# Two mixers, one core: the seam between them, with tile 49 split ahead of rows 6 and 7, row 5's affine steps a step sooner and every row turned one step later

## The chip, the core and the metric

The kernel runs on one core of a Trainium2 chip. The metric is the device time in microseconds (us), the median of three executions. A core has TensorE (PE, matrix products and transposes, results in the eight banks of PSUM), VectorE (DVE), ScalarE (ACT) and GpSimd (POOL), each with its own queue of instructions that run in order, and SyncE (SP), which here only issues DMAs. Engines wait for each other through semaphores.

## The reference, cut to what matters

Two layers with a mixer each, and behind them an attention block with a feed-forward part. The change lies at the seam of the two mixers:

```python
for i in range(2):
    y = gdn_mixer(x, ...) if i == 0 else gla_mixer(x, ...)
    x = layer_norm(DEEP_ALPHA * x + y, ln_g[i], ln_b[i])

def gdn_mixer(x, w_in, ..., w_out):     # gla_mixer alike
    p = x @ w_in                        # 1024 tokens, 1024 features in
    ...                                 # a scan over chunks, per head
    return o.reshape(B, T, GDN_VAL) @ w_out
```

The layer norm of a token needs its whole row of `y`: mean and variance, then `(x - mu) * rsqrt(var + eps) * g + b`. Its result, transposed so that features lie on partitions, is what the next mixer's `x @ w_in` takes.

## The kernel before, in words

The 1024 tokens are eight rows of 128 (rows 0 to 7, `y[:, n, :]`). Four groups g = 0 to 3 of the first mixer and two, g = 4 and 5, of the second each project twelve tiles of 128 weight columns, and then run a scan of ten steps n = 0 to 9 (`scan_step`, written once for each engine; `gdn_order` calls it). Step n works on the state of row n, turns row n - 1's output (`turn_out`), and adds row n - 2's product with the output weights (`out_half`, 2 halves of 12 products of 128x512, lines 803 to 805) to `y`.

Products are of float32 values in two parts, a high part (rounded, made by ACT) and a low part (the rest, made by DVE or POOL): hi x hi + lo x hi + hi x lo. `split(u)` makes both parts of weight tile u: ACT line 1338, DVE line 1951 (line 1949 for tile 48, which has 16 columns, twice, of which DVE makes only a small piece); the DVE event is `("pl", u)`. `half(u, b, hf)` (lines 630 to 633) is the projection of tile u for half of the tokens, rows 0 to 3 or 4 to 7: 24 products, 16 for tile 48.

In group 3 the rows of `y` become complete and go through the layer norm of the first mixer, spread over the engines:

- DVE `layer_stats(n - 2)`, lines 2159 and 2162: mean and variance of the row.
- POOL `layer_rstd(n - 2)`, lines 2720 to 2726: four small steps.
- ACT `layer_scale(n - 3)`, line 1458: the row times the scale plus the bias.
- the two affine steps, times `ln_g` and plus `ln_b`, `layer_affine`: POOL for rows 0 to 5 (lines 2730 and 2732), DVE for rows 6 and 7 (lines 2300 and 2302). Their event is `("yn", n)`.
- `norm(n)` on PE (line 835): the row is transposed, 2 x 4 transposes of 128x128 into two PSUM banks; ACT copies the high parts out (line 1495), DVE makes the low parts (line 2168), event `("xnl", n, hf)`. These are the inputs `X[0]`, `X[1]` of the next projections.

The order on each engine is the order in which the code is written. In group 3, rows 0 to 4 are turned at the end of steps 4 to 8. After step 9 PE runs, with tiles 48 and 49 paired: first half of 48, first half of 49, `norm` of rows 5 to 7, second half of 48, second half of 49. DVE's small piece of tile 48 is split in step 8. `place_(ring, event, emptied)` takes the next PSUM bank of a ring and makes PE wait until what was in it has been read. `R["p"]` is the ring of bank pairs 1 and 0 for projections (banks 0 and 1 hold `out_half`'s results too), `R["n"]` that of `norm`. SP stores `y` (`ysp`) after rows 6 and 7 are complete, behind tile 50's load, and issues tile 51's load when tile 50 is split.

Lines on PE, before the first products of tile 48:

```python
got = [place_(R["p"], ("proj", 48), ("low",)), place_(R["p"], ("proj", 49), ("pq", 4, 0))]
for hf in range(2):
    for u, b in zip((48, 49), got):
        run(half(u, b, hf))
    if hf == 0:
        for n in range(5, 8):
            norm(n)
```

Of the kernel before, what the change touches and what calls it, by code (L numbers as in the profile page):

```python
# [166 lines left out]
def program(nc, I, out):  # L167
    ctx = ExitStack()
    with ctx:
# [427 lines left out]
        def pe_program(e):  # L597
# [211 lines left out]
            def scan_step(g, n):  # L809
                if 1 <= n < 8:  # L810
                    with_state(g, n)
                if n >= 2:
                    out_half(g, n - 2, 0, (0, 1, 2))
                if n < 8:
                    new_values(g, n)
                if n >= 2:
                    out_half(g, n - 2, 0, (3,))
                if 1 <= n < 9:
                    turn_out(g, n - 1)
                if n < 8:  # L820
                    state_and_out(g, n)
                if n < 7:
                    turn_keys(g, n + 1)
                if n >= 2:
                    out_half(g, n - 2, 1, range(4))
                if g == 3 and 4 <= n < 9:
                    norm(n - 4)

            def norm(n):
                pe.wait_ge(("yn", n))  # L830
# [142 lines left out]

            for g in (4, 5):
                u0 = 49 + 12 * (g - 4)
                R["p"], R["v"], R["t"], R["f"], R["r"], R["n"] = Ring([1, 0], True), Ring([4]), Ring([5]), Ring([0, 1]), Ring([6, 7]), Ring([2, 3, 4, 5] if g == 5 else [4, 5])
                ring = Ring([6, 7])
                if g == 4:
                    got = [place_(R["p"], ("proj", 48), ("low",)), place_(R["p"], ("proj", 49), ("pq", 4, 0))]
                    for hf in range(2):  # L980
                        for u, b in zip((48, 49), got):
                            run(half(u, b, hf))
                        if hf == 0:
                            for n in range(5, 8):
                                norm(n)
                for n in range(8):
                    b = place_(ring, ("gkm", g, n), ("gkc", g, n))
                    pe.wait_ge(("low",), ("d", "wup"), ("d", "bgk"), ("one",))
                    mm(b[:, 0:256], lowT[0:33, n * 128:(n + 1) * 128], wup[:, (g - 4) * 256:(g - 3) * 256], True, True
                       ).then_inc(*did("gkm", g, n))  # L990
                for i in range(1 if g == 4 else 0, 4):
                    b = place_(R["p"], ("proj", u0 + i), ("pq", g, i))
                    for hf in range(2):
                        run(half(u0 + i, b, hf))
                gla_order(g, values2, tees, scan_step2)
# [325 lines left out]
        def act_program(e):  # L1321
# [147 lines left out]
            def scan_step(g, n):  # L1469
                if 1 <= n < 8:  # L1470
                    ac.wait_ge(("o1", g, n), ("gsq", g, n - 1))
                    for j in range(2):
                        c = slice(j * 256, (j + 1) * 256)
                        i_ = act(o1s[:, c], at("o1", g, n)[:, c], ACT.Copy, scale=v3(eg)[:, n, 2 * g + j:2 * g + j + 1])
                    i_.then_inc(*did("o1e", g, n))
                if n < 8:
                    ac.wait_ge(("vn", g, n), ("o", g, n - 1) if n else None)
                    act(vnew, at("vn", g, n), ACT.Copy).then_inc(*did("vne", g, n))
                if 1 <= n < 9:
                    turned_high(g, n - 1)  # L1480
                if n < 7:
                    turn_keys(g, n + 1)
                if g == 3 and n >= 3:
                    layer_scale(n - 3, "la")
                if n < 8:
                    head_squares(g, n, ob, o1s, pj(tmp16)[:, n, :])
                if g == 3 and 4 <= n < 9:
                    norm(n - 4)
                if n == 8:
                    split(12 * g + 12, ("o", g, 7))  # L1490

# [121 lines left out]
            for g in (4, 5):  # L1613
                u0 = 49 + 12 * (g - 4)
                if g == 4:
                    layer_scale(7, "la")
                    split(49, ended(4))
                    for n in range(5, 8):
                        norm(n)
                    ac.wait_ge(("proj", 48, 1), ("one",))  # L1620
# [308 lines left out]
        def dve_program(e):  # L1929
# [142 lines left out]
            def scan_step(g, n):  # L2072
# [35 lines left out]
                    add_half(g, n - 2, 1)  # L2108
                if n == 8:
                    split(12 * g + 12)  # L2110
                if g == 3 and 4 <= n < 9:
                    norm_split(n - 4)
                if g == 3 and n >= 2:
                    layer_stats(n - 2, 3, "la")

# [199 lines left out]
            for g in (4, 5):  # L2315
                u0 = 49 + 12 * (g - 4)
                if g == 4:
                    layer_affine(6, gdn_rows, [("d", "lng"), ("d", "lnb")], "la", "yn")
                    split(49)
                    layer_affine(7, gdn_rows, [("d", "lng"), ("d", "lnb")], "la", "yn")  # L2320
                    for n in range(5, 8):
                        norm_split(n)
                    split(50)
# [309 lines left out]
        def pool_program(e):  # L2633
# [73 lines left out]
                    rsqrt(r, ms).then_inc(*did("hn", g, n))  # L2707

            def scan_step(g, n):
                if g == 3 and n >= 4:  # L2710
                    layer_affine(n - 4, gdn_rows, [("d", "lng"), ("d", "lnb")], "la", "yn")
                if n < 8:
                    head_norm(g, n)
                if g == 3 and n >= 2:
# [562 lines left out]
```

## Time and profile before

| | us |
|---|---|
| median of three executions | 3395.48 |
| lowest and highest | 3391.42, 3397.43 |
| profiled execution | 3392.56 |
| its span, first to last instruction | 3390.8 |
| PE busy in it | 3214.0 (95%) |
| DVE, ACT, POOL busy | 1697.1, 1202.8, 533.8 |
| mean granted clock of PE | 0.978 of full speed |

How to read the rows further below. The page's first part gives for each engine its busy time, share of the span and number of instructions. A row of the timeline is: start in us from the span's start, duration in us, engine, line, operation, out<-in, shape and number of instructions in it, and in brackets how long the engine was idle before it and what it waited for. Durations of neighbouring instructions may overlap, above all on PE. A row of the stretches is: the stretch, its length, busy time (number of instructions) of PE, PEld (PE's weight loads), DVE, ACT and POOL, PE's granted clock (1.00 is 2.4 GHz, 0.50 is 1.2 GHz), the DMA engines' busy share and GB/s. A row of one line's instructions gives the number and the shortest, median and longest duration in ns.

### The profile page before, as it was taken

The numbers are of one execution on the slowest core, as the hardware profiler recorded it, in microseconds if no ns is written. First come the engines' busy times: TensorE is split into PE (matmuls) and PEld (weight loads), VectorE is DVE, ScalarE is ACT, GpSimd is POOL, SyncE is SP. The second block draws the span as 40 slices with busy tenths as digits, with TensorE's granted clock in tenths as the row PEclk, the third lists the DMA queues.
The fourth block names the chain that finished last, engine by engine and source line by source line (L and its number), as shares of the span: only waits on it lengthen the run. The fifth ranks groups of instructions, "written<-read, shape, count | busy, mean of one in ns | idle before, by whom it ended". The sixth has DMA issues, their size and how long they took to land.

```text
span 3390.8 us, 48503 instructions
## 1 busy us (share of the span) xinstructions
PE 3214.0 (95%) x19989; PEld 2658.8 (78%) x19989; DVE 1697.1 (50%) x3474; ACT 1202.8 (35%) x2403; POOL 533.8 (16%) x785
## 2 busy tenths in 40 slices
PE   8999999999999989899889999999999999999998
PEld 6778878877887767787767788778888788888886
DVE  3444445354444645545563799576643333234234
ACT  4442344244344433423353232466732311111113
POOL 0220112022012423203262132000110000000000
PEclk9999999999999989999989999999999999999999
DMA  2113102201220021132112132100042311111111
GB/s 103 38 39 114 42 20 76 87 27 44 100 87 33 32 72 51 49 104 88 53 65 77 38 106 82 56 1 1 1 174 100 131 38 62 38 50 50 50 50 50
DMA packets 59479, 210.12 MB, mean 62 GB/s; under 512 B 7015, under 2 KB 11721, under 8 KB 54522
## 3 DMA queue, kind: packets, MB, share of 16 engines
q1 hardware_dynamic: 59258, 207.02, 17.7%
q8 instruction: 157, 2.57, 0.3%
q14 instruction: 64, 0.52, 0.0%
HBM read 161.91 MB, written 45.09 MB: 61 GB/s over the span
## 4 chain that ended last, share of the span: by engine, by line
PE 85%; DVE 5%; ACT 4%; POOL 3%; issue 2%; DMA 1%; SPq 0%; POOLq 0%; DVEq 0%; ACTq 0%
PE pp L630 11%; PE pp L631 10%; PE pp L633 10%; PE pp L1237 9%; PE pp L1238 8%; PE pp L1239 8%; PE pp L803 2%; PE pp L805 2%; PE pp L804 2%; PE pp L1210 2%; PE pp L1194 2%; PE pp L731 1%; PE pp L761 1%; PE pp L745 1%; PE pp L743 1%
## 5 line engine op out<-in xcount | busy, mean ns | idle before, releaser
L630 PE MATMUL pp<-gx_hi,pw_hi 128*128 128x512 f32 x1504 | 617.0, 410 | 20.3 <-DVE pw_lo L1951 20.3
L633 PE MATMUL pp<-gx_hi,pw_lo 128*128 128x512 f32 x1504 | 595.8, 396 | 0.0
L631 PE MATMUL pp<-gx_lo,pw_hi 128*128 128x512 f32 x1504 | 594.8, 396 | 0.0
L630 PEld LDWEIGHTS pp<-gx_hi,pw_hi 128*128 128x128 f32 x1504 | 288.0, 191 | 86.0 <-DVE pw_lo L1951 20.7
L633 PEld LDWEIGHTS pp<-gx_hi,pw_lo 128*128 128x128 f32 x1504 | 287.2, 191 | 63.2
L631 PEld LDWEIGHTS pp<-gx_lo,pw_hi 128*128 128x128 f32 x1504 | 287.9, 191 | 55.4
L1237 PE MATMUL pp<-mix_hi,wt_hi 128*128 128x512 f32 x704 | 274.1, 389 | 2.8 <-DVE arena L2596 1.6
L1238 PE MATMUL pp<-mix_lo,wt_hi 128*128 128x512 f32 x704 | 273.9, 389 | 0.0
L1239 PE MATMUL pp<-mix_hi,wt_lo 128*128 128x512 f32 x672 | 261.4, 389 | 0.0
L1924 ACT ACTIVATE xT<-pp 128x1024 f32<-128x1024 f32 x22 | 22.6, 1029 | 535.4 <-PE pp L1239 535.4
L2628 DVE TENSOR_TENSOR xT<-xT,pp 128x1024 f32<-128x1024 f32 x22 | 26.9, 1221 | 368.8 <-ACT xT L1924 368.8
L1951 DVE TENSOR_TENSOR pw_lo<-arena,pw_hi 128x1024 fp32r<-128x1024 f32 x68 | 83.6, 1230 | 231.3 <-ACT pw_hi L1338 231.3
L1237 PEld LDWEIGHTS pp<-mix_hi,wt_hi 128*128 128x128 f32 x704 | 132.1, 188 | 30.6 <-DVE arena L2596 1.8
L1238 PEld LDWEIGHTS pp<-mix_lo,wt_hi 128*128 128x128 f32 x704 | 132.1, 188 | 27.4
L1239 PEld LDWEIGHTS pp<-mix_hi,wt_lo 128*128 128x128 f32 x672 | 126.1, 188 | 26.2
L2615 DVE TENSOR_TENSOR y_ffn<-y_ffn,pp 128x512 f32<-128x512 f32 x176 | 115.7, 684 | 57.3 <-PE pp L1239 56.5
L2886 POOL TENSOR_SCALAR small<-small 128x1 f32<-128x1 f32 x16 | 3.0, 190 | 821.9 <-ACT xT L1846 723.1
L1237 PE MATMUL pp<-wt_hi,a_hi 128*128 128x512 f32 x336 | 132.1, 393 | 0.0
L1238 PE MATMUL pp<-wt_lo,a_hi 128*128 128x512 f32 x336 | 131.0, 390 | 0.0
L1239 PE MATMUL pp<-wt_hi,a_lo 128*128 128x512 f32 x336 | 130.8, 389 | 0.0
L2421 DVE TENSOR_SCALAR_CACHE_REDUCE xT<-y,small 128x656 bf16<-128x656 f32 (+1 forms) x124 | 128.5, 1092 | 0.0
L1338 ACT ACTIVATE pw_hi<-arena 128x1024 fp32r<-128x1024 f32 x68 | 71.6, 1054 | 156.4 <-PE pp L633 119.2
(507 smaller groups left out, 6808.9 us busy)
## 6 DMA issues: line engine op xcount, KB each, us to landing
arena<-in_tiles_dram SPq DMA_DIRECT2D x73, 512.0 KB, 3.6
arena<-in_units_dram SPq DMA_DIRECT2D x33, 1024.0 KB, 4.8
y_scratch<-y SPq DMA_DIRECT2D x48, 512.0 KB, 2.9
y<-y_scratch SPq DMA_DIRECT2D x40, 512.0 KB, 4.6
xT<-in_tiles_dram SPq DMA_DIRECT2D x27, 512.0 KB, 4.0
xT<-in_w_outs_dram SPq DMA_DIRECT2D x12, 1024.0 KB, 7.2
arena<-gates_scratch SPq DMA_DIRECT2D x16, 512.0 KB, 3.4
xT<-in_wall_dram SPq DMA_DIRECT2D x3, 2048.0 KB, 10.0
```

The costliest lines, as they stand in the source:

```text
L630: mm(b[:, hs], wh[:, c], X[0][:, k, hs], k == 0, False)
L631: m = mm(b[:, hs], wh[:, c], X[1][:, k, hs], False, both and k == 7)
L633: m = mm(b[:, hs], wl[:, c], X[0][:, k, hs], False, k == 7)
L803: mm(b, hi[:, t, :], wh, t == 0, False)
L804: mm(b, hi[:, t, :], wl, False, False)
L1237: mm(o, l[0][:, c], r[0][:, d], first, False)
L1238: mm(o, l[0][:, c], r[1][:, d], False, False)
L1239: return mm(o, l[1][:, c], r[0][:, d], False, last)
L1338: act(parts(u)[0], tile_place[u], ACT.Copy).then_inc(*did("ph", u))
L1951: tt(lo, tile_place[u], hi.bitcast(F32), ALU.subtract).then_inc(*did("pl", u))
L2421: i_ = ts(vis[i], work[i], thr[:, i - 1:i] if bit < 31 else 0.0, None, ALU.is_ge, ALU.add, accum_out=count[:, i - 1:i])
L2615: tt(yv, yv, at("dn", j, n, hf), ALU.add).then_inc(*did("yd", j, n, hf))
```

## The change

The rows 0 to 4 of group 3 are turned (`norm` on PE and ACT, `norm_split` on DVE) at the end of steps 5 to 9 instead of 4 to 8; row 4 so comes behind row 7's products. POOL does row 5's affine steps in step 8, right behind row 4's, instead of in step 9. In front of group 4, ACT and DVE split tile 49 ahead of ACT's scale of row 7 and DVE's affine steps of row 6. PE asks for tile 49's banks only when tile 48's first half has been issued, and `norm` of rows 5 to 7 rotates over four banks.

```diff
@@ PE, ACT and DVE (norm_split), scan_step
-                if g == 3 and 4 <= n < 9:
-                    norm(n - 4)
+                if g == 3 and n >= 5:
+                    norm(n - 5)
@@ PE, group 4
-  R["n"] = ... Ring([2, 3, 4, 5] if g == 5 else [4, 5])
+  R["n"] = ... Ring([2, 3, 4, 5] if g == 5 else [4, 5, 6, 7])
-                    got = [place_(R["p"], ("proj", 48), ("low",)), place_(R["p"], ("proj", 49), ("pq", 4, 0))]
+                    got = {}
                     for hf in range(2):
-                        for u, b in zip((48, 49), got):
-                            run(half(u, b, hf))
+                        for u in (48, 49):
+                            if hf == 0:
+                                got[u] = place_(R["p"], ("proj", u), ("low",) if u == 48 else ("pq", 4, 0))
+                            run(half(u, got[u], hf))
@@ ACT, group 4
+                    split(49, ended(4))
                     layer_scale(7, "la")
-                    split(49, ended(4))
@@ DVE, group 4
+                    split(49)
                     layer_affine(6, gdn_rows, [("d", "lng"), ("d", "lnb")], "la", "yn")
-                    split(49)
                     layer_affine(7, gdn_rows, [("d", "lng"), ("d", "lnb")], "la", "yn")
@@ POOL, scan_step
-                if g == 3 and n >= 4:
+                if g == 3 and 4 <= n < 9:
                     layer_affine(n - 4, gdn_rows, [("d", "lng"), ("d", "lnb")], "la", "yn")
+                if g == 3 and n == 8:
+                    layer_affine(5, gdn_rows, [("d", "lng"), ("d", "lnb")], "la", "yn")
```

On PE, between row 7's products (lines 803 to 805) and tile 48's first half (lines 630 and 631), as a difference; line 835 is the turn of a row:

```order
 L804 MATMUL pp<-wo_lo,gx_lo 128x512
 L805 MATMUL pp<-gx_lo,ot_lo_76 128x512
+L835 MATMUL pp<-consts,y 128x128 x8
 L630 MATMUL pp<-gx_hi,pa_hi 128x512
 L631 MATMUL pp<-gx_lo,pa_hi 128x512
```

The eight transposes are row 4's; they stood ahead of row 7's products.

On POOL, steps 8 and 9 before, from row 4's affine steps on (2730 and 2732 are the affine steps, 2720 to 2726 the small steps of a row):

```order
L2730 TENSOR_TENSOR y<-y,arena 128x1024
L2732 TENSOR_TENSOR y<-y,arena 128x1024
L2720 TENSOR_SCALAR small<-small 128x1
L2660 TENSOR_TENSOR small<-small,consts 128x1
L2724 TENSOR_SCALAR small<-small 128x1
L2726 TENSOR_TENSOR small<-small 128x1
L2730 TENSOR_TENSOR y<-y,arena 128x1024
L2732 TENSOR_TENSOR y<-y,arena 128x1024
L2720 TENSOR_SCALAR small<-small 128x1
L2660 TENSOR_TENSOR small<-small,consts 128x1
```

and after (the same lines are numbered 2734, 2736 and 2724 to 2730 there):

```order
L2734 TENSOR_TENSOR y<-y,arena 128x1024
L2736 TENSOR_TENSOR y<-y,arena 128x1024
L2734 TENSOR_TENSOR y<-y,arena 128x1024
L2736 TENSOR_TENSOR y<-y,arena 128x1024
L2724 TENSOR_SCALAR small<-small 128x1
L2662 TENSOR_TENSOR small<-small,consts 128x1
L2728 TENSOR_SCALAR small<-small 128x1
L2730 TENSOR_TENSOR small<-small 128x1
L2724 TENSOR_SCALAR small<-small 128x1
L2662 TENSOR_TENSOR small<-small,consts 128x1
```

Row 5's pair moved from between the small steps of rows 6 and 7 to ahead of both.

On DVE before, from tile 48's piece on (2168: low parts of a turned row, 2159 and 2162: a row's statistics, 2151: a product added to `y`, 2300 and 2302: affine steps, 1951: a tile's split):

```order
L1949 TENSOR_TENSOR pa_hi<-arena,pa_hi 128x8x16
L2168 TENSOR_TENSOR gx_lo<-pp,gx_hi 128x4x128 x2
L2159 BN_STATS small<-y 128x6 x2
L2162 BN_AGGR small<-small 128x2
L2151 TENSOR_TENSOR y<-y,pp 128x512 x2
L2159 BN_STATS small<-y 128x6 x2
L2162 BN_AGGR small<-small 128x2
L2300 TENSOR_TENSOR y<-y,arena 128x1024
L2302 TENSOR_TENSOR y<-y,arena 128x1024
L1951 TENSOR_TENSOR pw_lo<-arena,pw_hi 128x1024
```

and after, from row 3's low parts, which now follow that piece (numbered two lines higher):

```order
L2170 TENSOR_TENSOR gx_lo<-pp,gx_hi 128x4x128 x2
L2161 BN_STATS small<-y 128x6 x2
L2164 BN_AGGR small<-small 128x2
L2153 TENSOR_TENSOR y<-y,pp 128x512 x2
L2170 TENSOR_TENSOR gx_lo<-pp,gx_hi 128x4x128 x2
L2161 BN_STATS small<-y 128x6 x2
L2164 BN_AGGR small<-small 128x2
L1953 TENSOR_TENSOR pw_lo<-arena,pw_hi 128x1024
L2302 TENSOR_TENSOR y<-y,arena 128x1024
L2304 TENSOR_TENSOR y<-y,arena 128x1024
```

Row 4's low parts moved to between row 7's additions and its statistics, and tile 49's split to ahead of row 6's affine steps.

## Rows read from the trace of the kernel before

**Rows 1.** The page, first part: PE to POOL, busy, share, instructions.
```profile
PE 3214.0 (95%) x19989; PEld 2658.8 (78%) x19989; DVE 1697.1 (50%) x3474; ACT 1202.8 (35%) x2403; POOL 533.8 (16%) x785
```

**Rows 2.** Stretches: PE, PEld, DVE, ACT, POOL, clock, DMA share, GB/s.
```profile
1200.40:1212.00 11.60, 8.33 (x33) 6.51 (x32) 5.18 (x10) 3.38 (x4) 5.23 (x6) 0.85 0.00 0
1212.00:1222.30 10.30, 3.91 (x16) 2.92 (x16) 6.92 (x8) 2.19 (x2) 7.45 (x8) 0.93 0.12 30
1222.30:1230.40 8.10, 8.03 (x24) 6.37 (x25) 2.38 (x3) 0.00 (x0) 0.00 (x0) 0.67 0.57 182
1230.40:1237.00 6.60, 4.28 (x25) 3.20 (x23) 3.27 (x5) 3.37 (x6) 0.00 (x0) 0.81 1.02 416
1237.00:1242.80 5.80, 5.77 (x16) 4.60 (x17) 0.69 (x1) 0.10 (x1) 0.00 (x0) 0.62 0.22 90
```

**Rows 3.** Timeline of PE, from step 4 to tile 48's second half.
```profile
1158.66 1.04 PE L835 MATMUL pp<-consts,y 128*128 128x128 f32 x8
1159.53 1.89 PE L761 MATMUL pp<-arena 128*128 128x256 f32 x8
...
1203.16 1.40 PE L835 MATMUL pp<-consts,y 128*128 128x128 f32 x8 [2.61 <-POOL y L2732]
...
1212.21 0.47 PE L630 MATMUL pp<-gx_hi,pa_hi 128*128 128x512 f32 x1 [0.87 <-DVE y L2151]
...
1222.37 0.80 PE L630 MATMUL pp<-gx_hi,pw_hi 128*128 128x512 f32 x1 [6.25 <-DVE pw_lo L1951]
...
1230.42 1.03 PE L835 MATMUL pp<-consts,y 128*128 128x128 f32 x8
...
1232.43 1.25 PE L835 MATMUL pp<-consts,y 128*128 128x128 f32 x8 [0.98 <-DVE gx_lo L2168]
...
1237.03 0.79 PE L630 MATMUL pp<-gx_hi,pa_hi 128*128 128x512 f32 x1 [0.56 <-DVE gx_lo L2168]
```

**Rows 4.** Timeline of POOL, steps 8 and 9.
```profile
1200.44 2.67 POOL L2732 TENSOR_TENSOR y<-y,arena 128x1024 f32<-128x1024 f32 x1
1209.19 0.21 POOL L2720 TENSOR_SCALAR small<-small 128x1 f32<-128x1 f32 x1 [6.08 <-DVE small L2162]
...
1210.62 2.38 POOL L2730 TENSOR_TENSOR y<-y,arena 128x1024 f32<-128x1024 f32 x1
1213.08 2.40 POOL L2732 TENSOR_TENSOR y<-y,arena 128x1024 f32<-128x1024 f32 x1
1215.56 1.07 POOL L2720 TENSOR_SCALAR small<-small 128x1 f32<-128x1 f32 x1
1216.71 1.54 POOL L2660 TENSOR_TENSOR small<-small,consts 128x1 f32<-128x1 f32 x1
```

**Rows 5.** Timeline of ACT, the same place.
```profile
1205.10 1.05 ACT L1338 ACTIVATE pa_hi<-arena 128x1024 fp32r<-128x1024 f32 x1
1210.71 1.24 ACT L1458 ACTIVATE y<-y,small 128x1024 f32<-128x1024 f32 x1 [4.57 <-POOL small L2726]
1218.88 1.24 ACT L1458 ACTIVATE y<-y,small 128x1024 f32<-128x1024 f32 x1 [6.93 <-POOL small L2726]
1220.02 1.04 ACT L1338 ACTIVATE pw_hi<-arena 128x1024 fp32r<-128x1024 f32 x1
```

**Rows 6.** DVE: line 2138's instructions in the scan (ns), then its timeline.
```profile
L2138 DVE TENSOR_TENSOR ot_lo<-arena,gx_hi x4: 684/1116/2177, 1127.6 to 1190.7; 128x512 fp32r<-128x512 f32 x4
...
1206.17 0.29 DVE L1949 TENSOR_TENSOR pa_hi<-arena,pa_hi 128x128 fp32r<-128x128 f32 x1 [4.67 <-ACT pa_hi L1338]
...
1207.58 1.28 DVE L2159 BATCH_NORM_STATS2 small<-y 128x6 f32<-128x512 f32 x2
...
1213.54 3.02 DVE L2300 TENSOR_TENSOR y<-y,arena 128x1024 f32<-128x1024 f32 x1
...
1221.10 1.22 DVE L1951 TENSOR_TENSOR pw_lo<-arena,pw_hi 128x1024 fp32r<-128x1024 f32 x1 [3.28 <-ACT pw_hi L1338]
...
1231.69 1.29 DVE L2168 TENSOR_TENSOR gx_lo<-pp,gx_hi 128x512 fp32r<-128x512 f32 x2 [6.97 <-ACT gx_hi L1495]
```

More of the change, by code:

```diff
@@ L975, in pe_program @@
                 u0 = 49 + 12 * (g - 4)
-                R["p"], R["v"], R["t"], R["f"], R["r"], R["n"] = Ring([1, 0], True), Ring([4]), Ring([5]), Ring([0, 1]), Ring([6, 7]), Ring([2, 3, 4, 5] if g == 5 else [4, 5])
+                R["p"], R["v"], R["t"], R["f"], R["r"], R["n"] = Ring([1, 0], True), Ring([4]), Ring([5]), Ring([0, 1]), Ring([6, 7]), Ring([2, 3, 4, 5] if g == 5 else [4, 5, 6, 7])
                 ring = Ring([6, 7])
                 if g == 4:
-                    got = [place_(R["p"], ("proj", 48), ("low",)), place_(R["p"], ("proj", 49), ("pq", 4, 0))]
+                    got = {}
                     for hf in range(2):
-                        for u, b in zip((48, 49), got):
-                            run(half(u, b, hf))
+                        for u in (48, 49):
+                            if hf == 0:
+                                got[u] = place_(R["p"], ("proj", u), ("low",) if u == 48 else ("pq", 4, 0))
+                            run(half(u, got[u], hf))
                         if hf == 0:
@@ L1486, in scan_step @@
                     head_squares(g, n, ob, o1s, pj(tmp16)[:, n, :])
-                if g == 3 and 4 <= n < 9:
-                    norm(n - 4)
+                if g == 3 and n >= 5:
+                    norm(n - 5)
                 if n == 8:
@@ L2110, in scan_step @@
                     split(12 * g + 12)
-                if g == 3 and 4 <= n < 9:
-                    norm_split(n - 4)
+                if g == 3 and n >= 5:
+                    norm_split(n - 5)
                 if g == 3 and n >= 2:
```

## Prediction

> **What bounds the kernel now.** I read the page's busy times first: TensorE (PE) is busy 95% of the span [rows 1], so a change can only pay where PE stands still or runs slowly. The code touched lies between the last scan steps of the first mixer (group g = 3) and the first products of the second one (tiles 48 and 49). The table of stretches shows what that place costs [rows 2]: from 1200.4 to 1242.8 us PE works 8.33 + 3.91 + 8.03 + 4.28 + 5.77 = 30.3 us out of 42.4, and the granted clock is 0.85, 0.93, 0.67, 0.81 and 0.62. So 12.1 us are idle, and about 4 more go to the slow clock: 16 products take 3.91 us at full clock (the stretch from 1212.0) and 5.77 in the last stretch, 24 would take 5.9 and take 8.03.
>
> Then the order of time on each engine says which wait ends last. PE waits at three places [rows 3]: 2.61 us for POOL's last affine step of row 4 (to 1203.16), 6.25 us for the low part of tile 49 (to 1222.37), and three times, the first 0.98 and the last 0.56 us, while rows 5 to 7 pass through two PSUM banks (1230.42 to 1237.03). Behind the 6.25 us stands a chain through three engines [rows 4 to 6]: POOL does row 5's two affine steps at 1210.62 and 1213.08; only then come the small steps of row 7 at 1215.56 and 1216.71 (1.07 and 1.54 us instead of 0.21 and 0.6, since VectorE (DVE) runs its own affine steps); ScalarE (ACT) scales row 7 at 1218.88, and only behind that makes tile 49's high part at 1220.02; DVE makes the low part at 1221.10; PE starts at 1222.37.
>
> **The change part by part.** I follow it in the times of the trace before.
>
> Row turns one step later. Step 4 loses eight transposes, 0.87 us of PE (1158.66 to 1159.53, [rows 3]), steps 5 to 8 keep as many as they had, and the eight of row 4 come behind row 7's products. PE has no notable gap in steps 5 to 7, so all engines stand 0.87 us earlier in them. In step 8 PE turns row 3, which is long ready, and doesn't wait 2.61 us for row 4. Its last product of row 6 lets the next instruction go at about 1200.4 before, 1199.55 after; row 3's transposes end at 1200.4, row 7's 24 products (5.9 us) at 1206.3, row 4's transposes at 1207.2. POOL ends row 4 at 1203.11 - 0.87 = 1202.24, so PE finds it ready. Tile 48's first half (16 products, 3.9 us) then runs to 1211.1. It used to wait 0.87 us for bank space of tile 49 (to 1212.21); that wait goes as well, because tile 49's banks are now asked for only after it.
>
> Tile 48's split comes earlier on ACT: before, it ended 2.99 us after the transposes began (1203.16 to 1206.15, [rows 3, 5]); after, 1199.55 + 2.8 = 1202.3. Its DVE part (0.29 us) then meets POOL, which starts row 5's affine pair at 1202.24. What does such a meeting cost? DVE's low part of a turned row takes 0.684 us at its shortest and 2.177 at its longest, and a DVE affine step took 3.02 us, where the split over as many columns takes 1.22, when it was issued while POOL's step of 1213.08 to 1215.48 ran [rows 4, 6]: it ended 1.08 us after POOL. I take that row: DVE is held until POOL's first step ends (1202.24 + 2.38 = 1204.6), so the split ends at 1204.9. By the nearer form, at most 1.5 us extra, it would end at 1204.1; with no hold at 1202.6. The Trainium skill (SBUF — State Buffer, section SBUF: two separate sides) says that a DVE instruction with two SBUF inputs and a GpSimd instruction lock each other out for a whole instruction. By that rule the hold is the whole rest of POOL's step, as in the row that I take; with no hold the sum would be 0.5 us better.
>
> DVE goes on with row 3's low parts (1.24 us, 1206.15) and row 6's statistics, which take 1.6 us to reach POOL (1207.58 to 1209.19, [rows 4, 6]): 1207.7. POOL's pair for row 5 takes 4.86 us (1210.62 to 1215.48), from 1202.24 to 1207.1, 1207.4 if DVE's split comes between. So moving it ahead of row 6's small steps costs nothing: that is the cover, 0.3 us wide. If the pair were longer, each us would add a us to all that follows.
>
> From there: row 6's small steps 1.52 us (1209.19 to 1210.71), 1209.2; ACT's scale 1.24, 1210.5; ACT copies row 4's first half 0.6, 1211.05; DVE's two low halves 1.29, 1212.3; row 7's statistics about 1.5 (those 1.6 less the way to POOL), 1213.8; tile 49's split on DVE 1.22, 1215.0 (ACT's part, 1.05 us, ends near 1212.6 and is covered). PE starts tile 49's first half at 1215.05 instead of 1222.37: **7.3 us gained**. Row 4's turn is on this chain (about 1.9 us of ACT and DVE), so putting it behind the last product isn't free; the 0.87 us of PE is, in the wait of 3.9 us that is left (1211.1 to 1215.05).
>
> What is late next? Tile 49's half takes 8.03 us as before (slow clock after the wait): 1223.1. Row 6's affine steps end at 1217.5. Row 7's small steps begin behind the statistics and meet three DVE steps in a row; at their duration of before (1215.56 to 1218.84, 3.3 us) plus 1.2 for the split, ACT scales row 7 by 1219.9 and DVE ends it at 1222.4. PE wants it at 1224.9: 2.5 us to spare.
>
> Four banks for rows 5 to 7. Before, three round trips took 6.61 us (1230.42 to 1237.03). After, the transposes run ahead, and DVE sets the pace: its first half starts 1.27 us after PE's (1231.69 - 1230.42), a half each 0.60 us, and tile 48's second half needs the fifth: 1.27 + 4 x 0.60 + 0.69 = 4.4. Row 7's banks come free at 1.9 and 2.6 us, when PE has just got there. **2.2 us gained**. If PE or ACT couldn't keep pace it would be 1 less.
>
> Tile 48's second half I leave at its 5.77 us. Everything behind it is the same work in the same order and moves as a whole; the loads of tile 50 and the stores of y start 2.3 us sooner and are needed 9.5 us sooner.
>
> The sum is 7.3 + 2.2 = 9.5 us. The profiled execution took 3392.56 us for a span of 3390.8, 2.9 below the median of the three runs (3391.4 to 3397.4), which would give 3383.1 for such an execution; I set the gain against the median: 3395.48 - 9.5 = **3386.0 us**. A difference under 0.2% (6.8 us, so down to 3388.7) can hardly be told from none.
>
> **The rivals.**
>
> The clock comes back as well. PE ran at full pace after the 0.87 us wait (first product 0.47 us, against 0.80 after 6.25 and 0.79 at 1237.03), and slowly after 2.61 (transposes 1.40 us instead of 1.04) [rows 3]. The waits left are 3.9 and about 1.4 us. If the clock holds at the second, 5.77 becomes 3.9: 3384.1; at both, 8.03 becomes 5.9 too: 3382.0. Against it speaks that 2.61 us was enough once, and that three waits of under 1 us among transposes sufficed too. Chance 0.20.
>
> The chain eats part of it. The cover of 0.3 us fails, because DVE is held once more by POOL or POOL by DVE (up to 2 us by the row that took 3.02), and row 7 comes too late for its transposes (up to 2 us). The gain is then 5.3 us: 3390.2. For it speaks that POOL's small steps took 1.07 and 1.54 us where DVE was busy; against it that DVE now has gaps while POOL works on row 5. Chance 0.20.
>
> Slower. The eight stores of y and tile 50's load begin at row 7's end and fill the transfer engines (share 1.02, 416 GB/s in the stretch from 1230.4, [rows 2]). SyncE issues tile 51's load behind the last store. Now PE is 9.5 us earlier and the stores only 2.3, so the distance shrinks by 7.2 us. Were tile 51 and those behind it later than their products, PE would wait for each of them; at about 3.5 us each for five tiles, less the gain, +8: 3403. It decides from the point at which the stores end more than 7 us after tile 50 is split. Against it: the stretch from 1237.0 on moves only 90 GB/s, so the stores were over by then. Chance 0.05.
>
> **How the numbers follow.** Forecast 0.55, clock 0.20, smaller gain 0.20, slower 0.05. Faster by over 0.2%: the forecast and the clock, less 0.05 for a forecast that lands above 3388.7: 0.70. Within 0.2%: 0.20 + 0.05 = 0.25. Slower: 0.05. The range goes down to 3381 (the clock case, and an execution 1 us luckier) and up to 3391 (the smaller gain, with 1 us of spread).
>
> **What would show each step.** The transposes of row 4 follow row 7's products without a POOL wait. Tile 48's first half starts with no wait. DVE's small split of tile 48 is held until POOL's step on row 5 ends. The wait before tile 49 is about 4 us, not 6.25, and its releaser is DVE's split, itself behind row 7's statistics and not behind ACT's scale of row 7. From the first transposes of row 5 to tile 48's second half it is 4.4 us. The stretch from 1200.4 loses 9.5 us in all. I am wrong if PE waits for row 7, if POOL's row 5 delays row 6 by more than 0.5 us, or if a later stretch gives the time back.

## The result, and the profile after

| | before | after |
|---|---|---|
| median, us | 3392.07 (5 executions) | 3379.01 (5 executions) |
| lowest, highest | 3390.63, 3397.43 | 3377.99, 3387.78 |
| ratio after / before, 95% interval | | 0.9963 (0.9949 to 0.9977) |
| profiled execution, its span | 3392.56, 3390.8 | 3387.78, 3386.1 |

The change makes the kernel 0.37% faster, about 12.6 us. Two further measurements of the same file gave 0.9967 (0.9954 to 0.9979) and 0.9962 (0.9949 to 0.9974), which are 11.2 and 12.9 us; their medians are 3383.75 and 3377.79 us. The forecast was 3386.0, with a range of 3381 to 3391: the sign is right, the time is below the range.

First PE's timeline after, from step 4's first product (line 761) to the first product of line 991 (989 before), which is where the seam ends:

```profile
1148.69 1.89 PE L761 MATMUL pp<-arena 128*128 128x256 f32 x8
...
1199.75 1.03 PE L835 MATMUL pp<-consts,y 128*128 128x128 f32 x8
...
1206.09 1.04 PE L835 MATMUL pp<-consts,y 128*128 128x128 f32 x8
1206.88 0.47 PE L630 MATMUL pp<-gx_hi,pa_hi 128*128 128x512 f32 x1
...
1214.96 0.76 PE L630 MATMUL pp<-gx_hi,pw_hi 128*128 128x512 f32 x1 [4.16 <-DVE pw_lo L1953]
...
1223.13 1.91 PE L835 MATMUL pp<-consts,y 128*128 128x128 f32 x16
1225.23 1.16 PE L835 MATMUL pp<-consts,y 128*128 128x128 f32 x8 [0.20 <-DVE gx_lo L2170]
1227.53 0.50 PE L630 MATMUL pp<-gx_hi,pa_hi 128*128 128x512 f32 x1 [1.13 <-DVE gx_lo L2170]
...
1236.84 5.25 PE L991 MATMUL pp<-arena 33*128 33x256 f32 x16
```

In the kernel before the same two ends stand here:

```profile
1148.17 1.89 PE L761 MATMUL pp<-arena 128*128 128x256 f32 x8
...
1248.34 5.71 PE L989 MATMUL pp<-arena 33*128 33x256 f32 x16
```

The seam so took 1248.34 - 1148.17 = 100.2 us before and takes 1236.84 - 1148.69 = 88.2 after: 12.0 us less. Against [rows 3] the wait for POOL (2.61 us) and the wait for bank space (0.87) are gone, the wait before tile 49 is 4.16 instead of 6.25, and the waits among the transposes are 0.20 and 1.13. The stretches of the same places, in the columns of [rows 2]:

```profile
1199.75:1211.00 11.25, 11.04 (x57) 9.03 (x55) 7.38 (x11) 3.80 (x6) 8.70 (x7) 1.00 0.09 26
1211.00:1214.90 3.90, 0.00 (x0) 0.00 (x0) 3.87 (x7) 1.39 (x2) 1.08 (x1) 0.84 0.04 3
1214.90:1223.10 8.20, 8.14 (x24) 6.47 (x25) 4.72 (x4) 1.24 (x1) 3.45 (x5) 0.66 0.12 17
1223.10:1227.50 4.40, 3.10 (x25) 2.51 (x23) 3.11 (x6) 3.20 (x6) 0.00 (x0) 1.00 0.93 350
1227.50:1231.30 3.80, 3.77 (x16) 3.11 (x17) 0.57 (x1) 0.00 (x0) 0.00 (x0) 1.00 1.02 419
```

Tile 49's first half still runs slowly (0.66, as the 0.67 before). Tile 48's second half, the last row, runs at full clock: 3.77 us where [rows 2] has 5.77 at 0.62. That is what the forecast left out.

The other engines' rows show who was waited for. DVE:

```profile
1202.45 2.53 DVE L1951 TENSOR_TENSOR pa_hi<-arena,pa_hi 128x128 fp32r<-128x128 f32 x1 [1.62 <-ACT pa_hi L1340]
1204.91 1.27 DVE L2170 TENSOR_TENSOR gx_lo<-pp,gx_hi 128x512 fp32r<-128x512 f32 x2
1206.11 1.27 DVE L2161 BATCH_NORM_STATS2 small<-y 128x6 f32<-128x512 f32 x2
...
1213.63 1.18 DVE L1953 TENSOR_TENSOR pw_lo<-arena,pw_hi 128x1024 fp32r<-128x1024 f32 x1
```

POOL:

```profile
1202.45 2.39 POOL L2734 TENSOR_TENSOR y<-y,arena 128x1024 f32<-128x1024 f32 x1
1204.92 2.39 POOL L2736 TENSOR_TENSOR y<-y,arena 128x1024 f32<-128x1024 f32 x1
1207.72 0.21 POOL L2724 TENSOR_SCALAR small<-small 128x1 f32<-128x1 f32 x1 [0.41 <-DVE small L2164]
```

ACT:

```profile
1209.24 1.25 ACT L1460 ACTIVATE y<-y,small 128x1024 f32<-128x1024 f32 x1 [6.81 <-POOL small L2730]
1210.39 1.06 ACT L1497 ACTIVATE gx_hi<-pp 128x512 fp32r<-128x512 f32 x2
1211.34 1.05 ACT L1340 ACTIVATE pw_hi<-arena 128x1024 fp32r<-128x1024 f32 x1
```

DVE's piece of tile 48, 0.29 us in [rows 6], took 2.53: it was issued together with POOL's first step on row 5 and ended at 1204.98, when that step had ended (1204.84). Row 6's small steps began at 1207.72 (forecast 1207.7), ACT's scale of row 6 at 1209.24 (1209.25), DVE's split of tile 49 at 1213.63 (1213.8), PE's tile 49 at 1214.96 (1215.05).

The profiled execution of the change, 3387.8 us, is the slowest of its five. Its seam is as short as that of the two later profiles (88.2, 88.5, 88.3); the rest of the span differs, and it is the clock that differs. The clock over the whole span, for the first, second and third profile of the change and the second profile of the kernel before:

```profile
core 0: 3386.1 us, clock 0.977
```
```profile
core 0: 3377.2 us, clock 0.980
```
```profile
core 0: 3374.9 us, clock 0.981
```
```profile
core 0: 3394.6 us, clock 0.976
```

The span times the clock is 3308, 3310 and 3311 us for the change, and 3313 and 3316 (3390.8 x 0.978) for the kernel before; a clock given to three places leaves 1.7 us of play in each. The spans of the change differ by 11.2 us and these products by 2.6. So what mainly sets the executions of one file apart is how much of the span is at half clock, and this scatter is as large as what was to be measured.

### The profile page after: what moved, and what is told of

The parts are those of the page before. It is cut to its first block, busy times and chain, and to the rows that moved or that the text cites. A ratio compares the mean times of both kernels' runs of the same rounds, so it can differ in the third digit from the quotient of the medians.

```text
span 3386.1 us, 48505 instructions
## 1 busy us (share of the span) xinstructions
PE 3215.8 (95%) x19989; PEld 2660.3 (79%) x19989; DVE 1696.7 (50%) x3474; ACT 1203.2 (36%) x2403; POOL 535.2 (16%) x785
## 4 chain that ended last, share of the span: by engine, by line
PE 85%; DVE 5%; ACT 4%; POOL 2%; issue 2%; DMA 1%; SPq 0%; POOLq 0%; DVEq 0%; ACTq 0%
PE pp L630 11%; PE pp L631 10%; PE pp L633 10%; PE pp L1239 9%; PE pp L1240 9%; PE pp L1241 9%; PE pp L803 2%; PE pp L805 2%; PE pp L804 2%; PE pp L1212 2%; PE pp L1196 2%; PE pp L731 1%; PE pp L761 1%; PE pp L745 1%; PE pp L1204 1%
## 5 line engine op out<-in xcount | busy, mean ns | idle before, releaser
L1340 ACT ACTIVATE pw_hi<-arena 128x1024 fp32r<-128x1024 f32 x68 | 71.7, 1054 | 154.9 <-PE pp L633 119.1
```

What stands on the lines that cost most here:

```text
L1340: act(parts(u)[0], tile_place[u], ACT.Copy).then_inc(*did("ph", u))
```

## The experiments

Each kernel was timed beside the kernel before, on the same chip. In the table all times are from step 4's first product on PE (line 761), read from PE's timeline of the profiled execution: where tile 49 starts, where row 5's transposes start, where tile 48's second half starts, how long its 16 products take, and the whole seam.

| kernel | tile 49 | row 5 turned | tile 48, second half | its products | seam | ratio to before |
|---|---|---|---|---|---|---|
| before | 74.2 | 82.3 | 88.9 | 5.8 | 100.2 | |
| before, second profile | 74.2 | 82.3 | 88.9 | 5.8 | 100.2 | 1.0009 (1.0000 to 1.0018) |
| the change | 66.3 | 74.4 | 78.8 | 3.8 | 88.2 | 0.9963 (0.9949 to 0.9977) |
| again | 66.3 | 74.8 | 79.2 | 3.8 | 88.5 | 0.9967 (0.9954 to 0.9979) |
| change_third | 66.1 | 74.6 | 79.0 | 3.8 | 88.3 | 0.9962 (0.9949 to 0.9974) |
| two_banks | 66.3 | 74.7 | 81.1 | 6.0 | 92.7 | 0.9982 (0.9972 to 0.9991) |
| split_late | 72.0 | 79.3 | 83.7 | 3.8 | 93.1 | 0.9984 (0.9975 to 0.9992) |
| row5_late | 64.4 | 71.5 | 75.9 | 3.8 | 85.2 | 0.9966 (0.9954 to 0.9978) |
| turn_early | 67.8 | 73.3 | 77.7 | 3.8 | 87.1 | 0.9969 (0.9957 to 0.9981) |
| banks_early | 66.2 | 71.8 | 76.2 | 3.8 | 85.5 | 0.9968 (0.9955 to 0.9981) |
| only_four_banks | 74.7 | 82.0 | 86.4 | 3.8 | 95.7 | 1.0004 (0.9996 to 1.0013) |
| four_again | 74.7 | 82.0 | 86.4 | 3.8 | 95.7 | 1.0003 (0.9994 to 1.0011) |
| only_split | 67.8 | 73.3 | 81.2 | 5.9 | 92.6 | 0.9983 (0.9974 to 0.9993) |
| filled | 66.2 | 71.7 | 76.1 | 3.8 | 85.4 | 0.9966 (0.9953 to 0.9980) |
| split_first | 62.0 | 68.0 | 74.7 | 5.8 | 86.0 | 0.9969 (0.9958 to 0.9979) |
| split_first2 | 61.9 | 67.4 | 74.2 | 6.0 | 85.8 | 0.9966 (0.9953 to 0.9978) |
| split_first3 | 62.9 | 68.4 | 72.8 | 3.8 | 82.1 | 0.9950 (0.9936 to 0.9964) |

Two things are to be kept apart in it. The seam of one file repeats to within 0.3 us, so a difference of 1 us in it is one. The whole time doesn't: the kernel before against itself came out at 1.0009, 3 us, so ratios that differ by 0.001 don't order the kernels.

**again: the changed kernel once more.** No edit.

> The changed kernel once more, for a second profile. The first profiled execution took 3387.8 us, the four others 3378.0 to 3381.3. Theory 'clock luck' (stretches of half clock, which fall differently in each execution, make the 7 us between them): the seam, from the first instruction of group 3's step 4 on PE (line 761) to the first product of line 991, is again 88 +- 1.5 us (100.2 in the kernel before), and PE's waits are again 4.2 us before tile 49 and 1.1 before tile 48's second half. Rival 'the change costs later' (it moves something behind the seam): the stretch behind the seam is again some 7 us longer than before's.

Seam 88.5, the same waits (4.16 and 1.13 us), and the stretch behind the seam, from the first product of line 991 to PE's last, took 2126.0 us where the first profile has 2134.8 and the kernel before 2128.2. The 7 us weren't the change's, and no cost of the change behind the seam shows.

**two_banks: one part undone.**

```diff
-  R["n"] = ... Ring([2, 3, 4, 5] if g == 5 else [4, 5, 6, 7])
+  R["n"] = ... Ring([2, 3, 4, 5] if g == 5 else [4, 5])
```

> The changed kernel with two banks instead of four for turning rows 5 to 7. Theory A (four banks are worth their round trips and also keep PE's clock up): from row 5's transposes to tile 48's second half 6.6 us instead of 4.4, and that half takes up to 5.8 us at a low clock instead of 3.9; seam 90 to 92 instead of 88; slower than the change by 2 to 4 us. Rival B (the clock has its own luck): 2.2 us slower and the second half still 3.9.

Its PE timeline, from row 5's transposes on:

```profile
1222.34 1.04 PE L835 MATMUL pp<-consts,y 128*128 128x128 f32 x8
...
1224.44 1.16 PE L835 MATMUL pp<-consts,y 128*128 128x128 f32 x8 [1.07 <-DVE gx_lo L2170]
...
1226.49 1.71 PE L835 MATMUL pp<-consts,y 128*128 128x128 f32 x8 [0.88 <-DVE gx_lo L2170]
...
1228.72 0.79 PE L630 MATMUL pp<-gx_hi,pa_hi 128*128 128x512 f32 x1 [0.53 <-DVE gx_lo L2170]
```

and the stretch of tile 48's second half:

```profile
1228.70:1234.70 6.00, 5.98 (x16) 4.75 (x17) 0.69 (x1) 0.13 (x1) 0.00 (x0) 0.59 0.85 345
```

6.4 us for the round trips instead of 4.4, and 6.0 for the products, at a clock of 0.59, instead of 3.8. Theory A holds: of the four banks' 4.5 us of seam about half is the round trips and half is the clock. The whole time points the same way: 0.9982 with two banks and 0.9962 to 0.9967 with four, though the intervals still touch (from 0.9972, up to 0.9979).

**split_late: the split's place undone.**

```diff
@@ ACT
-                    split(49, ended(4))
                     layer_scale(7, "la")
+                    split(49, ended(4))
@@ DVE
-                    split(49)
                     layer_affine(6, ...)
+                    split(49)
```

> The changed kernel with tile 49's split back behind ACT's scale of row 7 and DVE's affine steps of row 6. Theory A (the split's place is the main part of the gain): PE starts tile 49 at 6 us later, waiting about 10 us before it, released by DVE's split behind ACT's line 1340; seam 94; slower than the change by 6 us. Rival B (row 5's sooner affine steps alone carry the gain, since they bring row 7's small steps forward): under 2 us slower.

```profile
1220.19 0.76 PE L630 MATMUL pp<-gx_hi,pw_hi 128*128 128x512 f32 x1 [9.93 <-DVE pw_lo L1953]
```

PE waits 9.93 us before tile 49 and starts it 5.8 us later; theory A holds. The seam loses 4.9 us and not 5.8, since tile 49's half took 7.3 instead of 8.2 us: the slow part of it was shorter after the longer wait.

**row5_late: POOL's part undone.**

```diff
-                if g == 3 and 4 <= n < 9:
+                if g == 3 and n >= 4:
                     layer_affine(n - 4, ...)
-                if g == 3 and n == 8:
-                    layer_affine(5, ...)
```

> The changed kernel with row 5's affine steps on POOL back in step 9, between the small steps of rows 6 and 7. Theory A, from the trace of the changed kernel (row 5's pair holds DVE's small split by 2.2 us and keeps row 6's small steps waiting until 1207.7): without it row 6's scale comes 2 us sooner and PE starts tile 49 at about 1213.0 instead of 1215.0, although DVE's split of tile 49 is then held by POOL until row 5 is done; 2 us faster than the change, so that 'row 5 sooner' costs time. Rival B (it belongs to the gain): row 7's small steps come after row 5 again and something waits for them; slower by 2 us or more.

```profile
1207.82 0.29 DVE L1951 TENSOR_TENSOR pa_hi<-arena,pa_hi 128x128 fp32r<-128x128 f32 x1 [1.63 <-ACT pa_hi L1340]
```
```profile
1218.37 0.47 PE L630 MATMUL pp<-gx_hi,pw_hi 128*128 128x512 f32 x1 [2.21 <-DVE pw_lo L1953]
```

and the stretch of tile 49's half:

```profile
1218.30:1225.50 7.20, 7.13 (x24) 5.71 (x25) 4.73 (x4) 1.24 (x1) 3.45 (x5) 0.76 0.01 2
```

DVE's piece of tile 48 is back at 0.29 us, tile 49 starts 1.9 us sooner, and after a wait of 2.21 us its first product takes 0.47 us, full clock. But the clock falls within the half, which takes 7.2 us at a mean clock of 0.76. The seam is 3 us shorter than the change's. So "row 5 sooner", by itself, makes the change's own seam longer. In the whole time, 0.9966 against 0.9963, the expected 2 us can't be seen.

**turn_early: the row turns back where they were.** `norm(n - 4)` for steps 4 to 8 on PE, ACT and DVE again.

> The changed kernel with rows 0 to 4 turned at the end of steps 4 to 8 again. Theory A (tile 49 is bound by the chain through POOL, DVE and ACT, so the 2.6 us that PE waits for row 4 and its slow clock only take the place of the wait before tile 49): PE waits 2.6 us for POOL ahead of row 4's turn, then hardly at all before tile 49, whose first half runs at full clock (5.6 instead of 8.2 us); seam (step 4's first product of line 761 to the first of line 991) 86 to 88 against 88.2 to 88.5; same time as the change or 2 us faster. Rival B (turning later is a part of the gain): seam 91 to 92, slower than the change by 3 to 4 us.

```profile
1209.03 1.67 PE L835 MATMUL pp<-consts,y 128*128 128x128 f32 x8 [2.60 <-POOL y L2736]
...
1221.75 0.47 PE L630 MATMUL pp<-gx_hi,pw_hi 128*128 128x512 f32 x1 [0.89 <-DVE pw_lo L1953]
```

Theory A: the 2.60 us are back, the wait before tile 49 is 0.89 instead of 4.16, and tile 49's half takes 5.6 us at full clock. The seam is 1.1 us shorter than the change's. With the other parts in place, turning row 4 later only moved a wait.

**banks_early: tile 49's banks asked for ahead of tile 48 again.** `got` is made as in the kernel before.

> The changed kernel, but PE asks for tile 49's banks ahead of tile 48's first half again. Theory A (hidden wait): PE waits 1.9 us for DVE's addition of row 7 before tile 48 and 2.2 instead of 4.2 before tile 49, which starts at the same time; seam 88 +- 0.5, or up to 2.5 less where the shorter waits keep the clock up. Rival B: tile 48's delay passes through: seam 90.

```profile
1216.55 0.47 PE L630 MATMUL pp<-gx_hi,pa_hi 128*128 128x512 f32 x1 [1.78 <-DVE y L2151]
...
1222.48 0.50 PE L630 MATMUL pp<-gx_hi,pw_hi 128*128 128x512 f32 x1 [2.05 <-DVE pw_lo L1951]
```

One wait of 4.16 us became two of 1.78 and 2.05, tile 49 starts at the same time, and its half takes 5.6 instead of 8.2 us. So asking for tile 49's banks later, which the change does, costs 2.7 us of seam, and by the clock alone. The expectation allowed for up to 2.5.

**only_four_banks and four_again: one part alone, from the kernel before.** The ring `[4, 5, 6, 7]` and nothing else, twice.

> The kernel before with four banks for turning rows 5 to 7 and nothing else of the change. Theory A (its part is worth the same alone): from row 5's transposes to tile 48's second half 4.4 us instead of 6.6, and that half at a higher clock, 3.9 instead of 5.8 us; seam 96 to 98 instead of 100.2; 2 to 4 us faster than before. Rival B (it pays only after the other parts, since row 7 is late): no difference from before.

> The kernel before with only the four banks, once more, because its seam was 4.5 us shorter and its time 3392.6 us against 3392.1. Theory A (sampling: the whole time scatters by +-4 us): seam 95.7 +- 1.5 again and a time 2 to 5 us below before. Rival B (the shorter seam is given back elsewhere): seam 95.7 again and no difference again.

```profile
1239.08 0.50 PE L630 MATMUL pp<-gx_hi,pa_hi 128*128 128x512 f32 x1 [1.14 <-DVE gx_lo L2168]
```

That is tile 48's second half in only_four_banks. The seam is 4.5 us shorter both times: 2.2 by the round trips (4.40 us instead of 6.61), 2.0 by the clock in tile 48's second half, and 0.3 ahead of row 5's transposes. The whole time is that of the kernel before both times (1.0004, 1.0003). A gain of 4.5 us would be 0.9987, outside both intervals; against the kernel before's own 1.0009 it is not so clear. Rival B of four_again fits the numbers, and where the time would be given back no profile shows: behind the seam it took 2128.3 and 2128.2 us, the kernel before 2128.2 in both its profiles. All executions together say more. The span times the clock is 3315.7 us in median in both sets of 11, and 3318.9 and 3318.7 for the kernel before beside them, while the mean clocks are 0.9777 and 0.9780 against 0.9791 and 0.9787. So with the clock taken out about 3 us of the gain remain, and a lower mean clock offsets them in the time. Whether that clock is lower by chance or for a cause isn't shown.

**before_again: the kernel before once more.** No edit.

> The kernel before, once more, for a second profile. Theory A (the seam is fixed by its chain, the rest of the time varies with where half-clock stretches fall): seam, from step 4's first product of line 761 to the first of line 989, 100.2 +- 1.5 us again; the parts ahead of it and behind it differ from the first profile by up to 8 us. Rival B (the first profile's seam was an unlucky one): seam under 98.

Theory A: 100.2 us both times, and 2128.2 behind the seam both times; the part ahead of the seam took 1134.2 and 1137.5. The kernel's time against itself, 1.0009, says how far a ratio can be trusted.

**only_split: the other part alone, from the kernel before.** The edit of split_late, the other way, in the kernel before.

> The kernel before with only tile 49's split moved: on ACT ahead of row 7's scale, on DVE ahead of row 6's affine steps. Theory A (its place is the main part): DVE's split is held by POOL's step on row 5 to 1216.6 and PE starts tile 49 there instead of at 1222.4, with a wait under 1 us and so at full clock, 5.6 us for 24 products instead of 8; seam 92 to 94 instead of 100.2; 6 to 8 us faster than before. Rival B (it needs row 5 out of POOL's way and the later row turns): seam 97 or more.

DVE's rows, then POOL's:

```profile
1213.93 1.18 DVE L1951 TENSOR_TENSOR pw_lo<-arena,pw_hi 128x1024 fp32r<-128x1024 f32 x1
1215.02 3.42 DVE L2300 TENSOR_TENSOR y<-y,arena 128x1024 f32<-128x1024 f32 x1
```
```profile
1213.97 3.39 POOL L2732 TENSOR_TENSOR y<-y,arena 128x1024 f32<-128x1024 f32 x1
```

The split alone gives 7.5 us of the seam's 12.0 (92.6), and 6 us of the time. With the 4.5 us of the four banks alone that makes up the seam's whole gain; no run has just these two parts together. The expected hold came the other way round: DVE's split began just ahead of POOL's second step, and it was POOL's step that took 3.39 instead of 2.4, and then DVE's next one that took 3.42. Tile 49 started without a wait, at full clock (5.4 us for its half).

**filled: does the slow clock belong to the wait?** From the changed kernel; the 17 products are of no use to the result.

```diff
                             run(half(u, got[u], hf))
+                            if hf == 0 and u == 48:
+                                pe.wait_ge(("ob", 3, 7))
+                                for k in range(17):
+                                    mm(bank[6], parts(48)[0][:, 0:128], X[0][:, k % 8, 0:512], True, True)
```

> The changed kernel with 17 products into an unused bank behind tile 48's first half (3.9 us of work that nothing reads), which fill the wait of 4.2 us before tile 49. Theory A (the wait costs its own length and then a slow clock on top): PE starts tile 49 at the same time as in the change, now after about 0.3 us of wait and at full clock: 5.6 us instead of 8.2 to 8.5; seam 85.6 instead of 88.3; faster than the change by 2.7 us. Rival B (the clock is not set by this wait): seam 88.3.

```profile
1221.70 0.47 PE L630 MATMUL pp<-gx_hi,pw_hi 128*128 128x512 f32 x1 [0.16 <-DVE pw_lo L1957]
...
1227.27 1.91 PE L835 MATMUL pp<-consts,y 128*128 128x128 f32 x16
```

Tile 49 starts at the same time (66.2), 0.16 us after the last of the added products, and its half takes 5.6 us. The seam is 85.4, 2.9 less than the 88.3 of the change beside it. The wait of some 4 us costs its length and 2.6 to 2.9 us more. The expected gain in the whole time didn't come: the median of 11 executions is 3384.5 (3372.6 to 3391.8), 6.7 above the change's 3377.79, and the ratio 0.9966 against 0.9962.

**change_third: the third profile of the change.** No edit.

> The changed kernel a third time, beside the next two on the same chip. Seam 88.2 to 88.5, with tile 49's first half slow (8.2 to 8.5 us) and tile 48's second half at full clock (3.8 us), if the clock there is fixed by what PE does; if it is luck, one of the two differs. Time about 10 to 12 us below before.

Seam 88.3; waits of 4.00 and 1.14 us; 8.5 us for tile 49's half, 3.8 for tile 48's second. Its stretch behind the seam took 2122.9 us. Full clock in tile 48's second half came in all three profiles of the change, and in every other kernel whose waits there were 0.20 and 1.14.

**split_first: a further version.** From the changed kernel.

```diff
@@ ACT, scan_step, step 9: ahead of layer_scale(6) instead of ahead of layer_scale(7)
+                if g == 3 and n == 9:
+                    split(49, ended(4))
@@ DVE, scan_step, step 9: behind row 7's statistics
+                if g == 3 and n == 9:
+                    split(49)
+                    norm_split(4)
@@ POOL: row 5's affine steps behind row 7's small steps instead of behind row 4's affine steps
                     layer_rstd(n - 2, "la")
+                if g == 3 and n == 9:
+                    layer_affine(5, ...)
@@ SP, ahead of tile 50's load and the stores of y (in all three further versions)
-            sp.wait_ge(("yn", 6), ("yn", 7))
+            sp.wait_ge(("yn", 5), ("yn", 6), ("yn", 7))
```

> A further version, from the changed kernel: ACT splits tile 49 ahead of row 6's scale, DVE right behind row 7's statistics and ahead of row 4's low parts, and POOL does row 5's affine steps last, behind row 7's small steps. Theory A (what bounds tile 49 is what stands ahead of its split on ACT and DVE): PE has tile 49 within 1 us of the end of tile 48's first half, at full clock, then waits about 1.5 us for row 7; seam 82 +- 1.5 instead of 88.3; faster than the change by 5 to 7 us. Rival B (POOL holds DVE's split as it held tile 48's, or row 5 now comes last and late): seam 86 or more.

```profile
1214.17 3.40 DVE L2306 TENSOR_TENSOR y<-y,arena 128x1024 f32<-128x1024 f32 x1
1217.60 3.30 DVE L2308 TENSOR_TENSOR y<-y,arena 128x1024 f32<-128x1024 f32 x1
```
```profile
1216.56 3.25 POOL L2739 TENSOR_TENSOR y<-y,arena 128x1024 f32<-128x1024 f32 x1
```

Tile 49 started 4.3 us sooner and without a wait, as theory A has it, but rival B took the other half: DVE's steps on row 6 and POOL's on row 5 held each other. PE waited 0.47 us for row 5, and 2.00 us ahead of row 7's transposes for DVE's low parts, which stood behind its late affine steps; tile 48's second half ran slowly again. 86.0 instead of 82.

**split_first2: the same with row 5's steps between the small steps of rows 6 and 7.**

> The further version again, with POOL's affine steps of row 5 between the small steps of rows 6 and 7 (as in the kernel before), since the last one put them against DVE's affine steps of row 6, which then took 3.40 and 3.30 us instead of 1.22 each. Theory A (two engines hold each other): DVE's steps on row 6 take 1.2 us again, row 7 is ready 3 us sooner; tile 49 starts with under 1 us of wait, PE waits about 1.5 us for row 7; seam 82 +- 1.5 instead of 86.0, 85.2 and 88.3; the fastest of all. Rival B: the split of tile 49 is held by POOL for a whole step and seam is 85 or more.

```profile
1205.82 1.92 DVE L1954 TENSOR_TENSOR pw_lo<-arena,pw_hi 128x1024 fp32r<-128x1024 f32 x1
...
1208.86 2.23 DVE L2306 TENSOR_TENSOR y<-y,arena 128x1024 f32<-128x1024 f32 x1
```
```profile
1206.74 3.27 POOL L2737 TENSOR_TENSOR y<-y,arena 128x1024 f32<-128x1024 f32 x1
```

The row-6 steps took 2.23 and 1.23 us, better, but POOL began row 7's small steps only behind row 5, they took 3.3 us beside DVE's, and PE waited 2.59 us ahead of row 7's transposes for DVE's low parts, which stand behind row 7's affine steps. 85.8: the expectation of 82 missed again.

**split_first3: the same with row 5's steps where the change has them.**

> The further version a third time: tile 49's split first on ACT and behind row 7's statistics on DVE, and row 5's affine steps on POOL where the change has them, right behind row 4's. Theory A (POOL's steps on row 5 and DVE's on rows 6 and 7 hold each other, 2 + 4 steps; the change's place of row 5 keeps them apart, and pays only together with the earlier split): DVE's affine steps take 1.2 us each, row 7 is ready before PE asks for it, tile 49 waits about 0.8 us, tile 48's second half 1.1 us, both at full clock; seam 82 +- 1, the shortest of all; 5 to 6 us faster than the change. Rival B (something else is late, as in the two versions before): seam 85 or more.

```profile
1220.69 0.47 PE L630 MATMUL pp<-gx_hi,pw_hi 128*128 128x512 f32 x1 [0.80 <-DVE pw_lo L1954]
```
```profile
1221.92 1.22 DVE L2306 TENSOR_TENSOR y<-y,arena 128x1024 f32<-128x1024 f32 x1
1223.17 1.23 DVE L2308 TENSOR_TENSOR y<-y,arena 128x1024 f32<-128x1024 f32 x1
```

In the seam it is theory A: 0.80 us before tile 49, all of DVE's affine steps at 1.2 us, no wait for row 7, full clock throughout, seam 82.1. It has the lowest ratio of all: median 3376.69 us (6 executions) against 3393.78, ratio 0.9950 (0.9936 to 0.9964), which is 17 us under the kernel before. Its median is only 1.1 us under the change's beside it (3377.79, 0.9962), and the intervals overlap, so the expected 5 to 6 us over the change are shown in the seam and not in the time. "Row 5 sooner", which made the change's own seam longer, pays here, because POOL is done with row 5 before DVE comes to rows 6 and 7.

## Why the prediction was wrong, and where it was right

**Right: the chain.** The forecast put tile 49 at 1215.05, measured 1214.96; it put the two engines' meeting at DVE's piece of tile 48 and its end at 1204.9 (1204.98), the wait before tile 49 at 3.9 us (4.16), its releaser as DVE's split behind row 7's statistics, and the way from row 5's transposes to tile 48's second half at 4.4 us (1227.53 - 1223.13 = 4.40). Counted from step 4's first product, tile 48's second half starts 10.0 us sooner (88.9 to 78.8); the forecast was 9.5. PE never waited for row 7. The Trainium skill's rule on the two engines' lock (SBUF — State Buffer, section SBUF: two separate sides) agrees with the trace in both directions, also where POOL is the one that is held (3.39, 3.25 and 3.27 us instead of 2.4).

**The step that failed: the sentence "Tile 48's second half I leave at its 5.77 us".** It took 3.77 us (3.76 to 3.78 in all three profiles), so the seam gave 12.0 us and not 9.5 to 10. This was named as the first half of the clock rival (chance 0.20, 3384.1) and should have been the forecast. I set 1.4 us of wait beside 2.61, which had been enough to slow PE down, and didn't look at what the four banks do to the waits one by one. They leave 0.20 and 1.13 us, 1.33 in all; two banks leave 1.07, 0.88 and 0.53, 2.48 in all. Only the latter came out slow, in two_banks as in the kernel before. Whether the sum of the waits decides or their number, no run tells apart.

**The second cause is the point from which it was counted.** The gain was set against the median of three executions, 3395.48. The five executions of the comparison have 3392.07, so 3.4 of the 7.0 us by which 3379.01 lies under 3386.0 are the old median's error; the clock's 2.0 and the chain's 0.5 make most of the rest. Later sets of 16 to 27 executions of the kernel before have medians of 3392.1 to 3394.6, so the old one was 0.9 to 3.4 us high. The clock step alone, 3384.1, would have stayed inside the range, and so does one of the three medians of the changed kernel (3379.01, 3383.75, 3377.79): how far the time fell below the forecast is in part the luck of few executions. The range went down only 5 us, although executions of one file are 10 us apart and more (before: 3385.6 to 3403.9 in 23 executions).

**The rivals.** The smaller gain didn't come: the cover of 0.3 us ahead of row 6's small steps held, POOL even waited 0.41 us for DVE. The stores of y ran at 419 GB/s beside tile 48's second half and PE waited for no load behind them; ACT waited 1.54 us for one, as it did in the kernel before (2.1).

**Where the expected credit was wrong in kind.** The prediction treated row 5's sooner steps as free under a cover of 0.3 us. They weren't: they are the reason for that wait. Without them DVE's piece of tile 48 isn't held and tile 49 comes 1.9 us sooner (row5_late). I compared POOL's end with DVE's, and missed that DVE was late because of POOL. And turning rows later, which the change is partly about, was worth nothing in the seam (turn_early: 87.1 against 88.2), and asking for tile 49's banks later was worth nothing either (banks_early: 85.5). What pays are the split's place and the four banks.

**What stays open.** The four banks alone shorten the seam by 4.5 us in two profiles and the time not at all in 22 executions, though in the changed kernel the ratios point to some 5 us for them (two_banks). A lower mean clock goes with it; whether by chance or for a cause no run shows. The 2.7 to 3 us of seam that row5_late, banks_early and filled gain over the change don't show in the time either; with 5 to 11 executions of each the scatter can hide them.

## What to carry to other kernels

When one wait goes, ask how long the waits that stay are, one by one, since the clock behind them is part of their price: here, in the seam, splitting 4.16 us of wait into 1.78 and 2.05 was worth as much as filling it with work. Two engines that hold each other should have their large steps laid one after the other, and an edit that spoils one version (row 5 sooner) can be what a better one needs. Count a gain from many executions of the kernel before, and widen the range by their scatter.

## What the runs showed of the hardware

PE's clock after a wait: slow after waits of 9.93, 6.25 and 4.16 us, after 2.6 us with transposes behind it (1.40 to 1.92 us for eight instead of 1.04) and after three waits of 0.53 to 1.07 among transposes. After 2.21 us between products the clock was full for the first products and fell within the half (0.40 us for a product, then 0.63). It stayed at full speed after 2.05, 1.78, 0.89 and 0.80, and after 0.20 and 1.13 among transposes. In the slow cases a 24-product half took 7.2 to 8.5 us, at full clock 5.4 to 5.6.

A DVE step with both inputs in SBUF (a split or an affine step) and an affine step of POOL that meet were done one after the other, whichever came first: 128x128 took 2.53 us instead of 0.29, 128x1024 on DVE 3.40 and 3.42 instead of 1.22, 128x1024 on POOL 3.25 to 3.39 instead of 2.4. Not every DVE step is held: the low parts of a turned row, with one input from PSUM (`pp`), and a row's statistics ran at 1204.91 and 1206.11 in the change beside POOL's step of 1204.92 and took their usual 1.27 us.

Executions of one file on one chip differ by up to 18 us (3385.6 to 3403.9), while the seam repeats within 0.3 us. Much of this is the share of the span at half clock: the spans of these 23 executions times their clocks differ by 11 us, those of another 27 by 8 us where the times differ by 15, and the clock's three places alone leave up to 3.4 of it.
